# Attention of the second and third super tile: scores in batches of four, outputs later, one ring of four PSUM banks

## What was changed

In the super tiles after the first, a block's four scores are one step in place of two, put where the block's turn comes; its outputs are due 6 and 7 dense groups after it, in place of 3 and 4 after the second half; scores and outputs take their banks in turn from one ring of banks 4 to 7. With seven blocks and 32 dense groups the batches stand four groups apart, so that the outputs come two and three groups behind the next block's scores.

```diff
     psum_score = Ring(range(4, 6), banks)
     psum_att = Ring(range(6, 8), banks)
+    psum_block = Ring(range(4, 8), banks)
...
             def att_steps(tl, bi, gb):
...
+                ring_scores, ring_outs = (psum_block, psum_block) if si > 0 else (psum_score, psum_att)
...
-                            it["sc%d" % kv] = psum_score.take()
+                            it["sc%d" % kv] = ring_scores.take()
...
-                        it["pso"] = now["att"] = psum_att.take()
+                        it["pso"] = now["att"] = ring_outs.take()
...
+                def block():
+                    scores(0)()
+                    scores(1)()
+                if si > 0:
+                    return [(block, [out(0), out(1)])]
                 return [(scores(0), []), (scores(1), [out(0), out(1)])]
...
                 while begun < len(atts) and begun * (len(dense) - 4) <= (i - 2) * len(atts):
                     atts[begun][0]()
                     for k, out in enumerate(atts[begun][1]):
-                        weave.after(3 + k, out)
+                        weave.after((6 if si > 0 else 3) + k, out)
                     begun += 1
                 weave.long(fn)
```

## The computation

```python
q, k, v, z_a, gate_b, conv_in, z_b, u, v_c, z_c, gates = _mixer_inputs(yp, p)
y_a = _attn_prompt(q, k, v, sinks[l])          # window 128: a block sees itself and the block before
conv_out, conv_last = _causal_conv(zeros, conv_in, conv_w[l])
y_c = _spatial_gate(u, v_c, w_spatial[l], b_spatial[l])
yp = _merge(yp, y_a, gate_b * conv_out, y_c, z_a, z_b, z_c, gates, p)

# _sink_attend, per block of 128 queries, 2 kv heads x 4 query heads, head_dim 64
s = einsum("...qkgd,...skd->...kgqs", q, k) * HEAD_DIM ** -0.5 - slopes * dist
e = exp(s - mx);  prob = e / (e.sum(-1) + exp(sink - mx))
out = einsum("...kgqs,...skd->...qkgd", prob, v)
```

## Baseline

| what | before |
|---|---|
| median of 3 runs | 2953.25 us (2952.76 to 3357.96) |
| the profiled execution: time, and span of its slowest core | 2953.44 us, 2951.2 us |
| TensorE busy | 2861.5 us, 97% |
| VectorE, ScalarE, GpSimd busy | 45%, 40%, 42% |
| chain of waits that ended last | TensorE 88%, ScalarE 4%, issue 3%, VectorE 3% |
| granted clock of the cores | 0.996 to 0.998 |

### One profiled run, no edit

How to read it: one execution, slowest core, us unless ns; L and a number is a source line. 1 busy time by engine, 2 the same in 40 slices (tenths; PEclk the granted TensorE clock), 3 DMA queues, 4 the chain that set the end, 5 groups by cost and what they waited for, 6 DMA issues and landing times.

```text
span 2951.2 us, 59039 instructions; the slowest of 8 cores (2946.4 to 2951.2 us)
## 1 busy us (share of the span) xinstructions
PE 2861.5 (97%) x19167; PEld 1702.2 (58%) x19279; DVE 1337.7 (45%) x2846; ACT 1179.0 (40%) x2345; POOL 1236.3 (42%) x1346
## 2 busy tenths in 40 slices
PE   6999999999999999999999999999999999999999
PEld 4677556667686555545555555555565565555555
DVE  3533542543534533552454255236526625634633
ACT  5423632533535422632452254235225325334421
POOL 1633353353442633453164326425433532542632
PEclk9999999999999999999999999999999999999999
DMA  8553454565589673465346444459646556556452
GB/s 173 91 118 72 90 108 85 101 117 110 105 149 176 138 150 65 87 112 95 65 82 121 81 77 85 85 122 196 118 92 106 108 101 104 92 112 101 91 109 74
DMA packets 79863, 314.45 MB, mean 107 GB/s; under 512 B 17232, under 2 KB 39760, under 8 KB 50256
## 3 DMA queue, kind: packets, MB, share of 16 engines
q0 software_dynamic: 45024, 263.34, 50.4%
q1 hardware_dynamic: 34544, 47.33, 5.8%
HBM read 562.68 MB, written 19.15 MB: 197 GB/s over the span
## 4 chain that ended last, share of the span: by engine, by line
PE 88%; ACT 4%; issue 3%; DVE 3%; DMA 1%; POOL 1%; ACTq 0%; DVEq 0%; SPq 0%; POOLq 0%
PE ps L884 52%; PE ps L1056 13%; PE ps L1069 8%; PE ps L1024 4%; PE ps L987 4%; PE ps L945 1%; PE ps L977 1%; PE ps L895 1%; PE ps L921 1%; DMA ring<-wp 1%; ACT ps L1124 1%; DVE xnT L1234 1%; ACT tmp L1127 1%; POOL bt L1475 1%; PE ps L1035 0%
## 5 line engine op out<-in xcount | busy, mean ns | idle before, releaser
L884 PE MATMUL ps<-xnT,ring 128*128 128x384 bf16 (+4 forms) x10715 | 1884.7, 323 | 29.3 <-DVE MBR L1386 8.8
L884 PEld LDWEIGHTS ps<-xnT,ring 128*128 128x128 bf16 x10744 | 1023.9, 98 | 705.3 <-issue 85.2
L1394 DVE SCALAR_TENSOR_TENSOR tmp<-tmp,ps 128x384 f32<-128x384 f32 (+2 forms) x600 | 329.4, 549 | 833.1 <-ACT tmp L1202 687.7
L1202 ACT ACTIVATE tmp<-ps,BGH 128x384 f32<-128x384 f32 (+2 forms) x600 | 345.7, 576 | 816.8 <-PE ps L884 794.1
L1533 POOL TENSOR_TENSOR tmp<-tmp 128x384 f32<-128x384 f32 (+2 forms) x200 | 195.8, 979 | 517.7 <-DVE tmp L1394 517.7
L1475 POOL TENSOR_TENSOR bt<-PAB,BIAS 128x512 bf16<-128x512 f32 x288 | 359.0, 1271 | 81.4 <-ACT PAB L1145 80.7
L1417 POOL DMA_DIRECT2D ring<-wp x240 | 135.8, 566 | 605.1 <-PE ps L1069 233.0
L1056 PE MATMUL ps<-PAB,ring 128*128 128x384 bf16 (+2 forms) x1568 | 315.1, 323 | 4.1 <-DVE tmp L1220 2.3
L1533 POOL TENSOR_TENSOR MBR<-tmp 128x384 bf16<-128x384 f32 (+2 forms) x200 | 196.7, 984 | 199.6 <-DVE tmp L1394 199.6
L1069 PE MATMUL ps<-MBR,ring 128*128 128x384 bf16 (+2 forms) x1592 | 277.1, 324 | 2.0 <-DVE xT L1405 1.6
L1084 ACT ACTIVATE tmp<-ps 128x384 f32<-128x384 f32 (+3 forms) x216 | 101.9, 472 | 313.0 <-PE ps L884 306.8
(11 more groups left out here) (113 smaller groups left out, 2280.8 us busy)
## 6 DMA issues: line engine op xcount, KB each, us to landing
ring<-wp POOLq DMA_DIRECT2D x132, 1024.0 KB, 9.1
ring<-wp POOLq DMA_DIRECT2D x96, 1152.0 KB, 9.9
ring<-wp POOLq DMA_DIRECT2D x12, 512.0 KB, 5.3
xT<-xp SPq DMA_DIRECT2D x12, 384.0 KB, 25.5
sko<-ck SPq DMA_DIRECT2D x4, 960.0 KB, 15.7
svo<-cv SPq DMA_DIRECT2D x4, 960.0 KB, 21.3
xT<-xp SPq DMA_DIRECT2D x12, 256.0 KB, 7.6
VNW<-vnw SPq DMA_DIRECT2D x12, 256.0 KB, 9.0
```

Of the source, the lines that this page charges most:

```text
L884: mm = pe.matmul(out, w[:, k, c0:c0 + nc_], xnT[:, k, cols], start=(k == 0), stop=(k == NCH - 1))
L1202: act.activation(TMPS[tg.index][:, 0:tl.n], PSB[psg.index][:, 0:tl.n], AF.Tanh, bias=BGH[:, bcol:bcol + 1], scale=0.5).then_inc(up("tgh", ...
L1394: dve.scalar_tensor_tensor(tg[:, 0:n], tg[:, 0:n], 1.0, PSB[it["psa"].index][:, 0:n], op0=ALU.add, op1=ALU.mult).then_inc(up("tg", key), 1)
```

## On the chip

The edit hardly moved the run time (+0.46%).

| what | before | after |
|---|---|---|
| median | 2953.14 us (6 runs) | 2965.86 us (6 runs) |
| ratio, 95% interval | | 1.0046 [1.0034, 1.0059] |
| span of the slowest core, granted clock | 2951.2 us, 0.996 | 2962.9 us, 0.996 |
| second super tile, four attention and za stages | 273.9 us | 269.0 us |
| third super tile, the same | 257.9 us | 276.1 us |

The account below looks back on a forecast made before the run. The prediction took TensorE to bound the kernel in the second and third super tiles' attention and convolution stage. Sum: 2953 - 10 (turns) - 2 (idle time ahead of scores) + 4 (bank waits) = 2945 us, range 2937 to 2958.

Parts of the forecast that it names:

- TensorE bounds these stages: Attention and convolution stage, second and third super tile: TensorE is 97% busy, the other engines reach at most half of that.
- One turn between the dense form and the 64-row form less: Score pairs side by side, second and third super tile: one of two turns goes, 0.2 us in 52 blocks, 10 us saved.
- Short waits for a bank in the second super tile: Second pair of a batch waits for banks of the latest outputs: some 0.15 us a block, about 4 us lost.
- The later outputs wait for nothing: Outputs placed later, second and third super tile: they themselves wait for nothing, so no time is added.
- Idle time ahead of scores: TensorE ahead of scores: the ring of four banks removes some of 2.7 + 1.6 us idle, counted as 2 us saved.
- in the third the batches lie further apart: Third super tile: batches lie further apart than the second's block every four groups; no bank wait was added to the sum.
- Four exponentials in a row delay ScalarE's tanh: ScalarE in a batch: tanh comes later, and VectorE's product ahead of the output drain waits on it; no size of its own.
- The way to a slower kernel: Bank wait of 0.6 to 1 us in each of 28 blocks, half in others: some 35 us, about 2978 us; chance 0.02.

## Review

### Why the prediction was wrong

The main cause: the change asks for four exponentials in a row and there are three buffers for them. ScalarE stops ahead of the fourth until GpSimd has done the first product. In the third super tile two of the six batches of a layer (a batch is the four scores of a block, put in one step) stand right behind a z group, the last of each four dense groups, whose own product GpSimd must do first. ScalarE then stopped for 3.3 and 4.4 us with the work of the dense groups behind it, VectorE came late to the outputs, and TensorE waited 18.2 us in eight waits for a PSUM bank. A fourth buffer in that super tile alone, with nothing moved, took the kernel from 2965.9 to 2948.8 us.

- **TensorE bounds these stages, so only its own chain counts.** Right: each gain and loss was found as TensorE's turns, its waits, or a lower granted clock behind a wait.
- **One turn between the dense form and the 64-row form less, 0.2 us a block, 10 us in all.** The size of a turn holds. After the change 24 dense matmuls start at 2022.33 and take 3.90 us at 0.1625 us each; the four scores then cost what passes until 2026.86 beyond that, 0.63 us, where two pairs cost 2 x 0.43 us. The page "TensorEngine Tiling (Array Packing)" of the Trainium skill, section Key Properties, says that a change of tiling mode drains TensorE; this trace agrees that such a turn costs time, with 0.23 us saved by one turn to the 64-row form and back less. In the second super tile that is 6.4 us for 28 blocks, and late banks took about as much back.
- **Short waits for a bank in the second super tile, some 0.15 us a block, 4 us.** Right in kind, and somewhat small: 2.8 us are listed as waits, but by the time from a batch to the next dense matmul, 0.54 us where nothing hinders it, late banks cost some 6.0 us, 0.21 us a block.
- **The later outputs wait for nothing.** Nearly right (no such wait in the second super tile, two of 1.6 us together in the third), but not counted as a gain. Before, TensorE waited 3.4 us ahead of four outputs of the second super tile for GpSimd's products, and these waits are gone. With the change in the second super tile alone the kernel took 2947.1 us (ratio 0.9981 [0.9971, 0.9991]), and that super tile's stages gained 4.9 us. Turns, late banks and these waits make 6.4 - 6.0 + 3.4 = 3.8 us of it; the rest is not traced. So it is luck that this gain looks like that of the turns. No run tried the later outputs alone.
- **Idle time ahead of scores, 2 us less.** Of 2.7 us for ScalarE's exponentials and 1.6 us for another product of ScalarE, the 2.7 us are gone and the 1.6 us stay.
- **"in the third the batches lie further apart", so nothing is lost there.** This is the step that failed. The wait was looked for in the number of groups between an output and the batch that takes its bank, and that number is indeed larger there. But spreading six batches over 28 groups puts them before groups 2, 7, 12, 16, 21 and 26, and 12 and 16 lie right behind a z group. The term was put at nothing and measured 18.2 us of waits. With the second super tile's batches and outputs moved two groups on, so that each batch stands behind a z group, the kernel took 3024.7 us, and ScalarE's waits for a buffer there grew from 14.2 to 50.0 us.
- **Four exponentials in a row delay ScalarE's tanh.** Named, but without a price of its own. The buffers were not counted: four in a batch, three to hold them, so that ScalarE's work takes on GpSimd's lateness. The term of 4 us should have been some 6.0 us in the second super tile and 18.2 us in the third.
- **The way to a slower kernel** was seen in the right resource, the bank of the latest output, but in the wrong super tile (each block of the second) and at about 2978 us; the cause behind it was missed.

With the third super tile's batches every four groups, the kernel took 2958.5 us, and with a fourth buffer besides 2942.8 and 2945.8 us in two executions. The forecast of 2945 us lies near what a fourth buffer gives, but its sum had neither that buffer nor the waits of outputs that went; the agreement is no proof of it.

### What to carry to other kernels

When pieces of work are put together into a batch, count every ring that the batch takes from, not only the one that the change widens: a batch of n with n - 1 buffers ties its producer to the consumer's queue, and everything behind it in the producer's queue comes late. Then look at what stands ahead of the batch in the consumer's queue at each place where it lands; a rule that spreads batches evenly does not keep them clear of the groups with a long chain. Where a wait names a bank, follow it back engine by engine before giving it more distance: one group of distance more between outputs and the next scores left 2952.2 us, with the wait moved to the outputs. And where a stage gains what was forecast, look whether it gains it there: here turns saved and late banks came out even, and waits that nobody had listed made most of the gain.

### What the runs showed of the hardware

A small copy of VectorE can last as long as GpSimd's run of work. The same copy of 128x32 took 0.18 to 4.10 us, and in the run with a fourth buffer for exponentials in the third super tile the one of 4.10 us ended within 0.04 us of the end of GpSimd's four products; in the one layer where it took 0.38 us in place of about 4, though it too began inside such a run, the layer was 3.5 us shorter. The page "SBUF — State Buffer" of the Trainium skill, section Who interferes with whom, says that copies can take the port pair that VectorE shares with GpSimd, and that whoever comes second is fully blocked for the whole instruction of the other. These rows agree in kind, but the copy of 4.10 us outlasted one instruction: it stood past the ends of three products of 1.25 us. That it was this port was not tested.

A wait of TensorE can cost again behind it, by the granted clock. After the change, behind a wait of 2.54 us (a stretch of the third super tile: its length, busy time of PE, PEld, DVE, ACT, POOL, then the granted clock, 0.67):

```profile
2531.90:2537.10 5.20, 5.20 (x36) 2.91 (x35) 3.06 (x8) 1.85 (x4) 4.51 (x4) 0.67 0.08 16
```

In the run with the fourth buffer, behind a wait of 2.94 us:

```profile
2050.39:2053.20 2.81, 2.81 (x19) 1.15 (x20) 1.90 (x7) 0.00 (x0) 0.75 (x1) 0.50 1.01 186
```

There the granted clock was 0.50, the lower of its two levels (1.2 GHz), and eight matmuls took 2.72 us in place of 1.46 us. Not every such wait is followed by a fall: after the change, behind the wait of 2.30 us at 2035.58, sixteen matmuls took 2.77 us as ever, and in the run with the fourth buffer, behind one of 2.68 us at 2291.11, eight took 1.46 us.
